# Three seven-product pairs per gate/up chunk, the tiles of x scaled once, and a GpSimd share of the weight remainders

**Profiler page.** One profiled execution on the slowest core, in us unless ns is written; L12 is line 12 of the kernel. 1 busy time (PEld: TensorE's weight loads), 2 busy tenths in 40 slices (PEclk: granted clock), 3 DMA queues, 4 the chain that ended last, 5 costly groups with the idle time before them and its releaser, 6 DMA issues.

```text
span 1962.1 us, 26334 instructions
## 1 busy us (share of the span) xinstructions
PE 1945.9 (99%) x9646; PEld 1653.3 (84%) x9646; DVE 1570.1 (80%) x2016; ACT 1114.0 (57%) x1396; POOL 201.8 (10%) x127
## 2 busy tenths in 40 slices
PE   9999999999999999999999999999999999999998
PEld 7898888888888888888899988788888888888886
DVE  5755478888888868788699996688888888688787
ACT  6544465555555545555778875465555555455454
POOL 1000000000000000000489950000000000000000
PEclk9999999999999999999999999999999999999999
DMA  9645557666766766666355545557666667766564
GB/s 330 235 144 190 182 172 236 214 229 218 241 225 223 239 222 209 211 193 207 138 193 178 184 143 194 164 195 248 225 218 212 222 228 243 241 203 214 191 213 154
DMA packets 138011, 408.13 MB, mean 208 GB/s; under 512 B 15330, under 2 KB 38498, under 8 KB 137378
## 3 DMA queue, kind: packets, MB, share of 16 engines
q1 hardware_dynamic: 135796, 396.84, 61.7%
q0 software_dynamic: 2096, 9.70, 1.3%
HBM read 392.84 MB, written 13.63 MB: 207 GB/s over the span
## 4 chain that ended last, share of the span: by engine, by line
PE 97%; DVE 1%; ACT 1%; issue 0%; DMA 0%; POOL 0%; SPq 0%; DVEq 0%; ACTq 0%; POOLq 0%
PE acc L1705 68%; PE acc L1896 5%; PE acc L1897 5%; PE acc L1895 5%; PE acc L1716 4%; PE acc L1718 4%; PE acc L1717 4%; DMA raw<-in_units 0%; PE acc L2057 0%; PE acc L1757 0%; DVE x L1136 0%; PE acc L1755 0%; PE acc L2035 0%; ACT junk L698 0%; DVE acc L1119 0%
## 5 line engine op out<-in xcount | busy, mean ns | idle before, releaser
L681 ACT ACTIVATE w_hi<-raw 128x1024 fp32r<-128x1024 f32 x480 | 502.3, 1058 | 488.9 <-PE acc L1705 276.8
L1100 DVE TENSOR_TENSOR w_lo<-raw,w_hi 128x1024 fp32r<-128x1024 f32 x412 | 493.8, 1219 | 147.8 <-ACT w_hi L681 146.2
L1102 DVE SCALAR_TENSOR_TENSOR w_lo<-raw,vecs,w_hi 128x1024 fp32r<-128x1024 f32 x222 | 282.6, 1282 | 161.6 <-ACT w_hi L681 161.0
L681 ACT ACTIVATE w_hi<-raw,vecs 128x1024 fp32r<-128x1024 f32 x222 | 254.7, 1152 | 250.8 <-PE acc L1705 175.2
L1705 PE MATMUL acc<-w_hi,xT_hi 128*128 128x512 f32 x1240 | 383.4, 390 | 2.3 <-DVE w_lo L1102 1.7
L1705 PE MATMUL acc<-w_lo,xT_hi 128*128 128x512 f32 x1240 | 382.0, 389 | 0.0
L1705 PE MATMUL acc<-w_hi,xT_lo 128*128 128x512 f32 x1240 | 381.8, 389 | 0.0
L1705 PEld LDWEIGHTS acc<-w_hi,xT_hi 128*128 128x128 f32 x1240 | 231.7, 188 | 52.4 <-issue 3.5
L1705 PEld LDWEIGHTS acc<-w_lo,xT_hi 128*128 128x128 f32 x1240 | 232.7, 188 | 48.6
L1705 PEld LDWEIGHTS acc<-w_hi,xT_lo 128*128 128x128 f32 x1240 | 232.7, 188 | 48.5
L1716 PE MATMUL acc<-xT_hi,w_hi 128*128 128x256 f32 x640 | 181.2, 283 | 0.0
(11 more groups left out here) (276 smaller groups left out, 2697.9 us busy)
## 6 DMA issues: line engine op xcount, KB each, us to landing
raw<-in_units SPq DMA_DIRECT2D x702, 512.0 KB, 4.2
hid_turned_blocks<-tok SPq DMA_DIRECT2D x44, 256.0 KB, 4.1
tok<-hid_turned_blocks SPq DMA_DIRECT2D x176, 64.0 KB, 2.1
gpost<-in_post POOLq DMA_DIRECT2D x4, 1024.0 KB, 8.0
x<-in_x POOLq DMA_DIRECT2D x4, 512.0 KB, 8.2
c_raw<-in_consts POOLq DMA_DIRECT2D x4, 512.0 KB, 7.3
out<-x SPq DMA_DIRECT2D x8, 256.0 KB, 2.8
xT_raw<-in_xT SPq DMA_DIRECT2D x3, 512.0 KB, 7.2
```

The lines of the kernel that those rows point to most:

```text
L681: nc.scalar.activation(w_hi[:, s, :], raw[:, s, :], ACT.Copy, scale=scale).then_inc(hi_ready, 1)
L1100: ins = nc.vector.tensor_tensor(w_lo[:, s, :], raw[:, s, :], w_hi[:, s, :], ALU.subtract)
L1102: ins = nc.vector.scalar_tensor_tensor(w_lo[:, s, :], raw[:, s, :], vecs[:, gain:gain + 1], w_hi[:, s, :], ALU.mult, ALU.subtract)
```

**Timings so far.**

- median of 3 runs: 1963.16 us
- span of the profiled execution: 1962.1 us
- PE (TensorE) busy: 1945.9 us, 99%
- PEld (weight loads): 1653.3 us, 84%
- DVE (VectorE) busy: 1570.1 us, 80%
- ACT (ScalarE) busy: 1114.0 us, 57%
- POOL (GpSimd) busy: 201.8 us, 10%
- granted TensorE clock: 0.999 of full speed

**Computes.**

```python
D_MODEL, SEQ, DEPTH = 2048, 256, 2
D_FF = ((8 * D_MODEL // 3 + 255) // 256) * 256      # 5632
def swiglu_ffn(x, norm_pre, w_gate, w_up, w_down, norm_post):
    h = rms_norm(x, norm_pre)
    a = jax.nn.silu(jnp.einsum('bsd,df->bsf', h, w_gate)) * jnp.einsum('bsd,df->bsf', h, w_up)
    y = jnp.einsum('bsf,fd->bsd', a, w_down)
    return x + rms_norm(y, norm_post)
```

**Change tried.** The number of fast pairs changes: none in chunks 0 and 10, two (third and fourth quad) in chunk 1, three (second, third, fourth) in chunks 2 to 9. That is 26 per layer instead of 18. The tiles 0 to 7 of x are scaled once: tiles 4 to 7 while the last quad of chunk 0 is split, tiles 0 to 3 during chunk 1 (`join_x`, `scale_hi`, `scale_lo`); from then on all weights are split without a gain. GpSimd makes the remainder of the fourth unit of the first quad of chunks 2 to 10. The four sums of a pair become `begin_sums` (t3), `sum_corner` (corner, t2) and `end_sums` (t4), and the transposes and the `lo_hid` of chunk i - 1 stand between them. `add_parts` goes to the end of the chunk and waits for the sixth product of the last pair (`shared_filled`) instead of the seventh.

```diff
-FAST_QUADS = (1, 2)
+RESCALED = ((4, 4), (0, 2), (2, 2))
+
+def fast_quads(i):
+
+    if i not in FAST_CHUNKS:
+        return ()
+    return (2, 3) if i == FAST_CHUNKS[0] else (1, 2, 3)
+
...
+
+            k0, k = RESCALED[n]
+            return (gpost[:, 3 * BANK:] if n else tok[:, 0:DA]).rearrange("p (k c) -> p k c", k=k)
+
...
+            def split_aside(q0):
+
+                for i in range(2, FFC):
+                    q = q0 + 4 * i
+                    pool.wait_ge(hi_ready, hi_count(q, 3))
+                    nc.gpsimd.tensor_tensor(w_lo[:, 3, :], raw[:, 3, :], w_hi[:, 3, :], ALU.subtract).then_inc(lo_ready_aside, 1)
 
...
+                act.wait_ge(x_joined, len(RESCALED) * layer + n + 1)
+                k0, ks = RESCALED[n]
+                for k in range(ks):
+                    g = gain + k0 + k
+                    last = nc.scalar.activation(xT_hi[:, k0 + k, :], joined(n)[:, k, :], ACT.Copy, scale=vecs[:, g:g + 1])
+                last.then_inc(x_scaled_hi, 1)
 
             def open_ffn(e, par, q, gain):
...
+                split(q + 3, 0)
+                scale_hi(e // 2, 0, gain)
+                split(q + 3, 1)
+                split(q + 3, 2)
+                split(q + 3, 3)
...
+                    q = i * 4 + q0
+                    split_quad(q, *(gain, 0) if i == 1 else ())
...
+                                if i == 1 and c == 1 and s == 2:
...
                 qd = q0 + Q_FF
                 for j in range(2):
...
+            def join_x(layer, n, q, s):
+
+                dve.wait_ge(units_used, used_count(q, s))
+                if n == 2:
+                    dve.wait_ge(x_scaled, len(RESCALED) * layer + n)
+                k0, ks = RESCALED[n]
+                nc.vector.tensor_tensor(joined(n), xT_hi[:, k0:k0 + ks, :], xT_lo[:, k0:k0 + ks, :], ALU.add).then_inc(x_joined, 1)
+
+            def scale_lo(layer, n, gain):
+
+                dve.wait_ge(x_joined, len(RESCALED) * layer + n + 1)
+                dve.wait_ge(x_scaled_hi, len(RESCALED) * layer + n + 1)
+                k0, ks = RESCALED[n]
+                for k in range(ks):
+                    g = gain + k0 + k
+                    last = nc.vector.scalar_tensor_tensor(xT_lo[:, k0 + k, :], joined(n)[:, k, :], vecs[:, g:g + 1],
+                                                          xT_hi[:, k0 + k, :], ALU.mult, ALU.subtract)
+                last.then_inc(x_scaled, 1)
 
...
                 for t in range(T):
                     mean_square(x_sums, x_var, t, x_square(b, t, 3) + 1, x_var_ready)
+                split(q + 3, 1)
+                scale_lo(e // 2, 0, gain)
+                split(q + 3, 2)
+                split(q + 3, 3)
...
                     for s in range(2):
                         dve.wait_ge(raw_landed[s], landings(q, s) * 16)
-                    b11, b12, b21, b22 = [raw[:, s, h * BANK:(h + 1) * BANK] for s in range(2) for h in range(2)]
-                    t3, t2, t4 = [raw_sum[:, n * BANK:(n + 1) * BANK] for n in range(3)]
-                    after(nc.vector.tensor_tensor(t3, b12, b22, ALU.add))
+                    b11, b12, b21, b22 = pair_halves(q)
+                    sum_step[q] = step(nc.vector.tensor_tensor(raw_sum[:, 0:BANK], b12, b22, ALU.add))
+
...
                     for s in range(2):
                         dve.wait_ge(raw_landed[s], landings(q, s) * 16)
-                    b11, b12, b21, b22 = [raw[:, s, h * BANK:(h + 1) * BANK] for s in range(2) for h in range(2)]
-                    t3, t2, t4 = [raw_sum[:, n * BANK:(n + 1) * BANK] for n in range(3)]
-                    after(nc.vector.tensor_tensor(t3, b12, b22, ALU.add))
+                    b11, b12, b21, b22 = pair_halves(q)
+                    sum_step[q] = step(nc.vector.tensor_tensor(raw_sum[:, 0:BANK], b12, b22, ALU.add))
+
+                def sum_corner(q, raw_sum):
+
+                    b11, b12, b21, b22 = pair_halves(q)
+                    dve.wait_ge(dve_step, sum_step[q])
                     nc.vector.tensor_tensor(b12, b11, b12, ALU.add).then_inc(raw_corner_ready, 1)
-                    after(nc.vector.tensor_tensor(t2, t3, b11, ALU.add))
-                    nc.vector.tensor_tensor(t4, t2, b21, ALU.add).then_inc(raw_sum_ready, 1)
+                    sum_step[q] = step(nc.vector.tensor_tensor(raw_sum[:, BANK:2 * BANK], raw_sum[:, 0:BANK], b11, ALU.add))
+
+                def end_sums(q, raw_sum):
+
+                    b11, b12, b21, b22 = pair_halves(q)
+                    dve.wait_ge(dve_step, sum_step[q])
+                    nc.vector.tensor_tensor(raw_sum[:, 2 * BANK:3 * BANK], raw_sum[:, BANK:2 * BANK], b21, ALU.add).then_inc(
+                        raw_sum_ready, 1)
 
                 def lo_sums(n, raw_sum, sum_lo):
...
 
-                def add_parts(n, kept, z, dst):
-
-                    dve.wait_ge(sums_used, n)
+                def add_parts(kept, z, dst):
+
+                    dve.wait_ge(shared_filled, 2 * kept + 2)
...
-                        dve.wait_ge(rows_lo_ready, rows + 1)
-                        sum_units(q + 1, gate_sum(layer, i, 1), gate_raw_sum)
+                        lo_rows(rows + 1, xs_lo[:], gate_raw_sum.rearrange("p (a c) -> p a c", c=BANK), xs_hi[:])
                     if i - 1 in FAST_CHUNKS:
                         for t in range(T):
                             close(kept, 1 - z, parts, t, 1)
+                    if 1 in fast:
+                        begin_sums(q + 1, gate_sum(layer, i, 1), gate_raw_sum)
+                        sum_corner(q + 1, gate_raw_sum)
+                        end_sums(q + 1, gate_raw_sum)
                     split(q + 1, 0)
                     split(q + 1, 1)
                     if 1 in fast:
                         lo_sums(gate_sum(layer, i, 1), gate_raw_sum, gate_sum_lo[:])
+                    if i == 1:
+                        join_x(layer, 1, q, 1)
                     if i - 1 in FAST_CHUNKS:
                         dve.wait_ge(closed, closed_count(layer, i - 1))
                         hidden(i - 1, 0)
                         hidden(i - 1, 1)
                     split(q + 1, 2)
-                    turn_hidden(i - 1, 0)
-                    turn_hidden(i - 1, 1)
+                    if i == 1:
+                        scale_lo(layer, 1, gain)
                     split(q + 1, 3)
+                    if i == 1:
+                        join_x(layer, 2, q, 3)
+                        dve.wait_ge(rows_lo_ready, rows + 1)
                     if 2 in fast:
-                        sum_units(q + 2, gate_sum(layer, i, 2), gate_raw_sum)
+                        begin_sums(q + 2, gate_sum(layer, i, 2), gate_raw_sum)
+                        turn_hidden(i - 1, 0)
+                        sum_corner(q + 2, gate_raw_sum)
+                        turn_hidden(i - 1, 1)
+                        end_sums(q + 2, gate_raw_sum)
+                    else:
+                        turn_hidden(i - 1, 0)
+                        turn_hidden(i - 1, 1)
                     split(q + 2, 0)
                     split(q + 2, 1)
                     if 2 in fast:
                         lo_sums(gate_sum(layer, i, 2), gate_raw_sum, gate_sum_lo[:])
+                    if i == 1:
+                        scale_lo(layer, 2, gain)
                     split(q + 2, 2)
                     split(q + 2, 3)
-                    lo_hid(i - 1, 0)
-                    lo_hid(i - 1, 1)
-                    split(q + 3, 0, gain + 4)
-                    split(q + 3, 1, gain + 5)
+                    if 3 in fast:
+                        begin_sums(q + 3, gate_sum(layer, i, 3), gate_raw_sum)
+                        lo_hid(i - 1, 0)
+                        sum_corner(q + 3, gate_raw_sum)
+                        lo_hid(i - 1, 1)
+                        end_sums(q + 3, gate_raw_sum)
+                    else:
+                        lo_hid(i - 1, 0)
+                        lo_hid(i - 1, 1)
+                    split(q + 3, 0)
+                    split(q + 3, 1)
+                    if 3 in fast:
+                        lo_sums(gate_sum(layer, i, 3), gate_raw_sum, gate_sum_lo[:])
+                    split(q + 3, 2)
+                    split(q + 3, 3)
                     if fast:
-                        add_parts(gate_sum(layer, i, fast[-1]), closing(layer, i - 1), z, parts)
-                    split(q + 3, 2, gain + 6)
-                    split(q + 3, 3, gain + 7)
+                        add_parts(closing(layer, i - 1), z, parts)
                 qd = q0 + Q_FF
 
                 def lo_batch(n):
...
                     q = i * 4 + q0
-                    fast = FAST_QUADS if i in FAST_CHUNKS else ()
+                    fast = fast_quads(i)
                     if i - 1 in FAST_CHUNKS:
                         pe.wait_ge(parts_ready, closing(layer, i - 1))
+                    if i == 2:
+                        pe.wait_ge(x_scaled, len(RESCALED) * (layer + 1))
                     quad(q, xT_hi, xT_lo, 0, z, start=True)
```

120 lines of the change are left out of this document (77 added, 43 removed).

**After the run.** The kernel now needs 0.90% more time.

The changed kernel takes 1980.94 us, the median of 5 runs (1978.11 to 1983.39), where the kernel before takes 1963.16. The ratio is 1.0090, with a 95% interval of 1.0077 to 1.0103. The prediction said 1981.

What follows compares the result with a forecast made beforehand. TensorE's matmuls were taken to bound the kernel, with the hand-over path now too long: 1962.1 + 17 (16 later chunks) + 1.5 (chunk 1) = 1980.6, said as 1981 us; range 1955 to 2010.

Steps and rivals of the forecast that it cites:

- Removed work: TensorE, gate/up chunks: 16 more pairs, each 3 matmuls less, save 10.9 us; a three-pair chunk would last 41.48 us.
- The path, term by term: Three-pair chunk: landing, VectorE to second transpose, store, fetch, loads, sums, last quad take 42.9 us against TensorE's 41.5.
- The store and the fetch: SP's queue after the second transpose: store 3.1 us, then four fetch issues waiting for it, 1.9 us.
- The sum: Later chunks: 4.0 + 13.3 + 3.1 + 1.9 + 5.2 + 5.0 + 10.4 = 42.9 us, so TensorE waits 1.4 us in each.
- tail: Later chunks: slow stores and loads count in full once every chunk has a wait, adding 0.3 us per chunk.
- the anchor at TensorE: Chunk path counted from TensorE's start of each chunk, with its last quad of 10.4 us included.
- Chunk 1: Chunk 1 of each layer: about 0.4 us late at first remainder, 0.3 wait at third pair; 1.5 us for both layers.
- Rival 1: Later chunks: second store and loads land at their short end, 41.4 us, TensorE never waits; 1953 us, chance 0.12.
- Rival 3: Later chunks: stores and loads stay as slow as before, 45.1 us per chunk; 2015 us, chance 0.15.
- Rival 4: Gate/up chunks: GpSimd's unit and VectorE block each other; between 1985 and 2020 us, chance 0.06.

Runs made afterwards that it cites:

- the kernel with the mended queue: Changed kernel with hidden-value splits at the chunk's end and SP's queue ordered third-quad loads, stores, last-quad loads, fetch: 1954.93 us, ratio 0.9955.
- The run with the split at the end: Changed kernel with both hidden-value splits moved from the last quad's sums to the end of the chunk: 1978.97 us, ratio 1.0079.
- the fastest kernel: the kernel with the mended queue, plus ScalarE's first three copies of chunk 1 ahead of `xs_hi`: 1952.92 us, ratio 0.9946.

**Why the prediction came out right, and where its steps missed.**

**Removed work.** The shape holds: a chunk without waits lasts 41.48 us in the kernel with the mended queue, as worked out.

**The path, term by term**, in the chunk from T = 511.8. The second quad's second unit landed near T + 4.1 (predicted 4.0), and the second transpose ended at T + 17.4 (17.3): right.

**The store and the fetch were not the steps that I took them for.** The sum waits for the second store's landing, 3.1 us, and then for four fetch issues, 1.9. The store took 2.1 us, below the lower end of 2.6, but nothing waited for it: issued at 529.21, it had landed at 531.3, and the fifth fetch, the first that needs it, had its turn in the queue only later (SP's queue):

```profile
531.98 0.43 SPq L555 DMA_DIRECT2D tok<-hid_turned_blocks  x1
```

What stood in the path was SP's own issuing: the second store, a load, and all eight fetches, one every 0.48 us. Together that is 533.87 - 529.18 = 4.7 us, in 11 of the 16 later chunks (4.9 to 5.9 in the others), against 5.0 in the sum. That the two are near each other is luck: a wait that did not happen was charged, and four issues were left out. For the store itself, 2.8 us was not the nearest row either. Over the whole kernel before, line 512 has

```profile
DMA to landing us min/median/max: 2.3/4.1/6.1
```

where the earlier trace rows cover 340 to 680 us only; the four stores behind the last chunk of each layer, issued 1.8 and 2.4 us after the nearest load, took 2.3 to 3.0.

The loads took 5.1 (5.2), and from the landing to TensorE's first matmul it was 5.0 (5.0).

**The sum** gave 42.9 us a chunk before its tail; the three stretches show 43.31, 42.93 and 43.23. It gave 1.4 us of wait for each later chunk and 0.3 for the tail, and the profile shows 17 waits of 20.3 us in all, each with `w_lo` as releaser, as predicted. From start to start, 16 of them are the later chunks' with 22.6 us, so 1.4 each. **What was wrong is how the path closes.** I anchored it at TensorE's start of each chunk, with a last quad of 10.4 us in the sum. The loop runs over VectorE and the transfers alone, from the last quad's landing to that of the next chunk's second quad 14.8 + 4.7 = 19.5 us, in place of the last quad's sums, the last quad itself and the first term of the prediction, 5.0 + 10.4 + 4.0 = 19.4. The two are near each other because VectorE takes nearly as long as TensorE there (the text had 9.9 against 10.4). So the number was right by the length of a path that was not the one in force. The run with the split at the end shows what that costs: by the anchor at TensorE it had to be a gain.

**Chunk 1.** Predicted 0.4 us at its head and 0.3 at the third pair, for each layer. Measured: 1.1 at the head of both, and 0.5 at the later pair in the first layer, nothing in the second. VectorE's last row sum and ScalarE, at chunk 1 of the changed kernel, against the earlier trace rows:

```profile
290.18 0.56 DVE L1232 TENSOR_TENSOR gpost<-gpost 128x384 f32<-128x384 f32 x1
...
290.86 1.49 ACT L930 ACTIVATE xs_hi<-gpost 128x1536 fp32r<-128x1536 f32 x1 [6.80 <-DVE gpost L1232]
292.25 4.26 ACT L724 ACTIVATE w_hi<-raw,vecs 128x1024 fp32r<-128x1024 f32 x4
```

The first copies start at 292.25. TensorE was free for the chunk at 293.6 here and at 295.2 before, so the copies are 1.4 us ahead of it instead of 4.3. That their place behind `xs_hi` is the cause is shown by the run with the copies ahead, in which both waits are gone. Besides, `scale_lo` took 1.67 us on VectorE, where I had said 1.0.

**Slow transfers: the tail was mis-sized.** 0.3 us a chunk were added, 4.8 in all. The waits spread from 0.4 to 3.0 us, but their mean is the 1.4 of the sum without a tail. The later chunks lost 22.6 - 10.9 = 11.7 us, where the forecast had 17. The stores had few slow ones (2.0 at least, 3.2 at most), the loads took 3.1 to 6.9.

**The rivals.** Rival 1 put the turn at 9.3 us between the second transpose and the second landing; it was 9.3 to 11.2 in the later chunks, with the shortest waits (0.4 and 0.6 us) at 9.4 and 9.3, so the point was about right and hardly ever reached, though the store was even shorter than it asked. The kernel with the mended queue comes near its time, 1954.9 against 1953, but by another mechanism: its stores take 3.0 us and more in the later chunks, and the loads no longer stand behind the fetch. Rival 3 fell with the store of 2.1 us. Rival 4 fell here: GpSimd at work in the chunk above,

```profile
513.15 2.40 POOL L624 TENSOR_TENSOR w_lo<-raw,w_hi 128x1024 fp32r<-128x1024 f32 x1 [40.83 <-ACT w_hi L724]
```

lies for the most part beside the four closing adds at 512.32 to 514.80, which read one operand from PSUM, TensorE's accumulators. It takes the 2.4 us of the earlier trace rows, and the adds keep the 0.6 us of each that they take elsewhere. But its mechanism exists. In the fastest kernel the chunks are shorter, and the first sum of a pair, which reads both operands from `raw`, sometimes starts before GpSimd is done:

```profile
546.31 1.09 DVE L1442 TENSOR_TENSOR gpost<-raw 128x512 f32<-128x512 f32 x1 [0.64 <-DMA raw<-in_units]
...
544.45 2.41 POOL L623 TENSOR_TENSOR w_lo<-raw,w_hi 128x1024 fp32r<-128x1024 f32 x1 [39.08 <-ACT w_hi L723]
```

GpSimd ends at 546.86 and the sum at 547.40, 0.54 us later: it takes 1.09 us instead of 0.69, as if it had begun only when GpSimd was done. In the kernel with the fetch last, an overlap of 0.44 us gives 0.99. The Trainium skill's page "SBUF — State Buffer" (section "SBUF: two separate sides") says just this of a VectorE instruction with two SBUF inputs beside a GpSimd one that reads SBUF: the one that starts first blocks the other wholly. The trace agrees. It costs 0.4 us at most there, since only the end of GpSimd's unit is met, and TensorE did not wait for it.

**What is left over.** The waits in the gate/up chunks are 25.3 us, measured from start to start, less 10.9 saved is 14.4; the forecast had 17 + 1.5 for this, and the span grew by 17.1. So the closeness of 1981 owes something to luck: 4.1 us too many in the chunks were made up by time that was not in the sum. Two parts of it are found. After each of the 19 waits the next matmuls start a little late (0.31 us from the first to the second instead of 0.23), 0.1 us each time and 2.0 in all. And time was lost near 1157 us, between the two layers' dense parts:

```profile
1154.00:1156.00 2.00, 2.00 (x17) 1.90 (x16) 2.00 (x6) 1.34 (x3) 2.00 (x2) 1.00 0.00 0
1156.00:1158.00 2.00, 2.00 (x8) 1.64 (x8) 1.90 (x6) 2.00 (x6) 2.00 (x2) 0.52 0.57 164
1158.00:1160.00 2.00, 2.00 (x7) 1.67 (x6) 2.00 (x6) 2.00 (x7) 2.00 (x1) 0.63 0.73 209
```

At a clock of 0.52 and 0.63, 4 us hold 2.3 us of work, so 1.7 are lost. What brought it about stays open: TensorE was busy ahead of it. Against both, the same product stands at 246.6 us where it stood at 248.2, so the part ahead of the change was 1.6 us shorter in this execution. That gives 16.5 of 17.1; the last 0.6 us stay open.
